# A decoder block on eight cores: first phase reordered, weight casts moved, gains of the output weights spread, squares in pieces, last pair's output projection two units later

## Chip, cores and metric

The kernel runs on the 8 cores of one Trainium2 chip; each core computes 4096 of the 32768 rows with the same program. The metric is the device time of the slowest core in microseconds (us). Engines are named as in the profile: PE (TensorE), DVE (VectorE), ACT (ScalarE), POOL (GpSimd), SP (the queue that issues most DMAs).

## The reference

One hybrid layer: a dilated attention of 12 heads beside a gated chunk mixer of 4 groups, then a squared-ReLU MLP.

```python
def reference(x, norm1_g, w_in, ...):
    h = x
    hn = rms_norm(h, norm1_g[l])
    proj = hn @ w_in[l]                      # q, k, v (768 each), u, z (256 each)
    attn = mixture_of_dilations(q, k, v, slopes)   # windows 128/1, 512/4, 2048/16
    gmlp = chunked_spatial_gating(u, z, ...)       # gelu, layer norm, 128 x 128 causal mix
    mixed = concat([rms_norm(attn, attn_out_g), rms_norm(gmlp, gmlp_out_g)])
    h = h + mixed @ w_out[l]
    hn = rms_norm(h, norm2_g[l])
    h = h + square(relu(hn @ w_ff1[l])) @ w_ff2[l]
    return rms_norm(h, final_norm_g)
```

d_model is 1024, d_ff 4096, the sequence 8192, the batch 4. A core holds half a sequence and reads 2048 rows before it (the halo) for keys and values.

## The kernel before

All order is written by hand: each engine runs its own program (`sp_program`, `pool_program`, `pe_program`, `act_program`, `dve_program`), and semaphores tie them. There are three phases.

**First phase** (`for J in range(15)`, four steps `i` each). 48 tiles of 128 rows of x come in, 4 to a group; group j is of kind j % 3 (0 and 1: own rows, 2: halo). For tile n, SP loads `xt` (L508 to L509, four buffers, tile n+4 is asked for at step n), ACT takes its sum of squares (`norm_x`, L1097 to L1101, three tiles ahead), DVE scales it (`scale_x`, L1295, two ahead), PE transposes it (`transpose_x`, L843), and ACT or DVE copies it out (`evac_x`). For an own group, PE makes u and z of the group before (`uz`, L865) and, three iterations later, its v tiles (L886, 8 tiles of 384 columns); for a halo group it makes 6 k tiles (L880) and 8 v tiles in one iteration. The k and v tiles rotate over two PSUM banks (2 and 3); even ones are emptied by ACT, odd ones by DVE (`evac_h`). SP stores a group's v to the DRAM scratch `vrs` with `store_v`, at the head of the next iteration, between two loads of x. An own group also goes through gelu (ACT L1110, which changes the function table), a layer norm (ACT, DVE, POOL), a 128 x 128 mix on PE (`mix`, L899, banks 0 and 1) and a gate (POOL `gate_shift` L729, `gate` L736). POOL's queue holds, between these, eight casts of w_ff1 from DRAM to DRAM in bf16 (`w1s`, L779, 1 MB written each), one per iteration from J = 4.

**Attention phase**: 12 pairs P of 24 units (`SLOTS`): scores on PE (`qk`, L994), exp on ACT (L1170), ALiBi weights on DVE (`bias`, L1420, bf16), P V on PE (L1021), accumulation on DVE (L1446, L1448, from PSUM). The next pair's q and k projections (L931) fill PE's slots. POOL's queue has the casts of w_ff2 (`w2s`, L816). In pair 7 `mixT[0]` is loaded; in pair 8 ACT multiplies the eight slices of w_out by their gains (`fold_gain`, L1189, from `wof`, loaded by `load_wof`); after pair 9's casts POOL squares mixT[0] (`square_attn`, L753, one instruction of 128 x 4096), and after pair 10 mixT[1]. In pair 11, units 4 to 13, the first output projections of tile 0 run (`prologue_items`: "oa" and "og" L948, transposes "th" L954; each adds its result on DVE L1393 to `h1`, which holds the residual rows `x_res`), and units 16 to 23 carry the first eight FF1 tiles (L968).

**MLP phase**: 8 tiles T of 512 rows, FF1 (L968), relu on ACT (L1218), square on POOL (L760), FF2 (L1054); the next tile's output projection fills in.

The functions that the change touches:

## Time and profile before

| | us |
|---|---|
| median of 3 runs (1931.02 to 1944.0) | 1937.01 |
| the profiled execution | 1934.94 |
| its span, core 6, the slowest | 1933.9 |
| first transposition to last v tile | 13.0 to 396.2 |
| first exp of pair 0 / of pair 11 | 408.9 / 842.2 |
| last exp | 917.7 |

A view's times are us from the span's start on core 6. "Busy" adds up an engine's instructions; idle time before an instruction is put down to whoever released it. PEclk is the granted TensorE clock (1.00 is 2.4 GHz, half of it 1.2 GHz). Iteration J of the first phase starts where its first transposition starts on PE.

### The profile page before, as it was taken

Reading aid. Unit: us, or ns where it says so; the run is one execution under the profiler, and the core shown is the slowest. Engines: PE = TensorE matmul, PEld = TensorE weight load, DVE = VectorE, ACT = ScalarE, POOL = GpSimd, SP = SyncE. Lnnn points to the kernel's source line nnn. Section 1 sums busy time; section 2 is a strip of 40 time slices with the busy share of each in tenths; the row PEclk is TensorE's granted clock in tenths of the full one; section 3 lists DMA queues with packets and bytes.
Section 4 is the critical chain, followed back from the end, with each engine's and each line's share of the span. In section 5 each row is a group of like instructions: output and inputs, shape, how many; then the busy total and the mean of one; then the engine's idle time right before and its main releaser. Section 6 shows DMA issues by size and latency. Waiting matters only on the chain.

```text
span 1933.9 us, 33630 instructions; the slowest of 8 cores (1917.7 to 1933.9 us)
## 1 busy us (share of the span) xinstructions
PE 1746.4 (90%) x11460; PEld 911.7 (47%) x11460; DVE 869.2 (45%) x1226; ACT 876.6 (45%) x1517; POOL 424.9 (22%) x357
## 2 busy tenths in 40 slices
PE   3677876899999997887899999999999999999997
PEld 2344544556556654544444444444444444444443
DVE  3545554348999997988412303214123032140102
ACT  4544453258999998875412313313223032131221
POOL 1212111200000000110322423314234133142330
PEclk9798998999999999998999999999999999999999
DMA  9585856256766577642635464356552643555433
GB/s 214 131 144 141 137 155 123 64 126 150 171 154 144 121 177 176 155 123 65 219 120 183 155 229 152 121 186 228 168 183 108 228 159 134 187 208 180 135 128 114
DMA packets 184132, 299.46 MB, mean 155 GB/s; under 512 B 115360, under 2 KB 134176, under 8 KB 174112
## 3 DMA queue, kind: packets, MB, share of 16 engines
q1 hardware_dynamic: 178176, 265.29, 43.1%
q0 software_dynamic: 5792, 32.02, 11.5%
q8 instruction: 98, 1.61, 0.4%
q14 instruction: 66, 0.54, 0.1%
HBM read 288.40 MB, written 57.67 MB: 179 GB/s over the span
## 4 chain that ended last, share of the span: by engine, by line
PE 68%; ACT 12%; issue 8%; DMA 7%; DVE 4%; ACTq 0%; SPq 0%; DVEq 0%
PE ps L1054 23%; PE ps L968 22%; ACT P L1170 6%; PE ps L948 6%; PE ps L886 5%; PE ps L931 4%; DMA xt<-x_halo 3%; PE ps L1021 2%; DMA xt<-x_own 2%; PE ps L994 2%; ACT acc L1178 2%; PE ps L865 1%; PE ps L880 1%; PE ps L954 1%; ACT junkx L1097 1%
## 5 line engine op out<-in xcount | busy, mean ns | idle before, releaser
L968 PE MATMUL ps<-hn2T,W1b 128*128 128x512 bf16 x2048 | 456.6, 380 | 2.3 <-ACT rl L1218 2.3
L1054 PE MATMUL ps<-W2b,aT 128*128 128x512 bf16 x2048 | 443.3, 379 | 0.0
L760 POOL TENSOR_TENSOR aT<-rl 128x512 bf16<-128x512 f32 x256 | 273.8, 1081 | 529.4 <-ACT rl L1218 529.2
L1054 PEld LDWEIGHTS ps<-W2b,aT 128*128 128x128 bf16 x2048 | 200.4, 98 | 241.6
L968 PEld LDWEIGHTS ps<-hn2T,W1b 128*128 128x128 bf16 x2048 | 199.3, 98 | 240.9 <-issue 5.5
L1170 ACT ACTIVATE P<-ps 128x1024 bf16<-128x1024 f32 x288 | 283.5, 1023 | 32.0 <-PE ps L994 30.7
L1218 ACT ACTIVATE rl<-ps 128x512 f32<-128x512 f32 x256 | 151.3, 597 | 275.7 <-PE ps L968 232.8
L1461 DVE TENSOR_TENSOR h<-h,ps 128x512 f32<-128x512 f32 x64 | 44.0, 688 | 508.8 <-PE ps L1054 508.8
L1224 ACT ACTIVATE junkc<-h 128x512 bf16<-128x512 f32 x64 | 40.3, 630 | 402.8 <-DVE h L1461 396.1
L1420 DVE TENSOR_TENSOR P<-P,wt 128x1024 bf16<-128x1024 bf16 x288 | 205.1, 712 | 24.7 <-ACT P L1170 24.1
L1021 PE MATMUL ps<-P,vaug 128*128 128x128 bf16 (+1 forms) x1920 | 178.9, 233 | 18.7 <-DVE acc L1448 12.9
L931 PE MATMUL ps<-hnT,wqk 128*128 128x512 bf16 x768 | 184.3, 385 | 0.0
L1021 PEld LDWEIGHTS ps<-P,vaug 128*128 128x128 bf16 x1920 | 134.7, 99 | 73.1 <-issue 33.6
L994 PE MATMUL ps<-qT,kT 64*128 64x128 bf16 (+1 forms) x1920 | 123.8, 240 | 21.8 <-ACT P L1170 20.3
L1448 DVE TENSOR_TENSOR acc<-acc,ps 128x512 f32<-128x512 f32 x192 | 130.2, 678 | 14.9 <-PE ps L1021 13.8
L948 PE MATMUL ps<-wo,mixT 128*128 128x512 bf16 x512 | 126.9, 393 | 9.0 <-DVE h L1393 9.0
L886 PE MATMUL ps<-wv,hnT 128*128 128x384 bf16 x512 | 93.1, 340 | 28.0 <-ACT vst L1116 28.0
L1393 DVE SCALAR_TENSOR_TENSOR h<-ps,ra,h 128x512 f32<-128x512 f32 x64 | 48.0, 750 | 142.4 <-PE ps L948 139.1
L931 PEld LDWEIGHTS ps<-hnT,wqk 128*128 128x128 bf16 x768 | 68.4, 98 | 83.3 <-issue 9.0
L753 POOL TENSOR_TENSOR sq<-mixT 128x4096 bf16<-128x4096 bf16 x8 | 56.1, 7016 | 188.2 <-DMA mixT<-mixs 171.7
L994 PEld LDWEIGHTS ps<-qT,kT 64*128 64x128 bf16 x1920 | 70.4, 123 | 55.6 <-issue 33.4
L1455 DVE TENSOR_TENSOR att<-acc,rec 64x512 bf16<-64x512 f32 x96 | 72.3, 753 | 39.7 <-ACT rec L1182 36.5
(95 smaller groups left out, 1447.2 us busy)
## 6 DMA issues: line engine op xcount, KB each, us to landing
W1b<-w1s SPq DMA_DIRECT2D x64, 1024.0 KB, 8.7
W2b<-w2s SPq DMA_DIRECT2D x128, 512.0 KB, 7.2
vaug<-vrs SPq DMA_DIRECT2D x36, 512.0 KB, 6.2
xt<-x_own SPq DMA_DIRECT2D x32, 512.0 KB, 8.6
h<-x_res SPq DMA_DIRECT2D x32, 512.0 KB, 7.4
out<-ot SPq DMA_DIRECT2D x32, 512.0 KB, 6.3
vrs<-vst SPq DMA_DIRECT2D x12, 768.0 KB, 5.9
xt<-x_halo SPq DMA_DIRECT2D x16, 512.0 KB, 8.5
```

The lines of the kernel that those rows point to most:

```text
L760: gp.tensor_tensor(out=aT[:, f, :], in0=rl[n % 2][:], in1=rl[n % 2][:], op=ALU.mult).then_inc(aT_done, 1)
L886: i = pe.matmul(ps[:, 2 + h % 2, 0:384], lhsT=rows.rearrange("p (n r) -> p r n", r=4)[:, k[2], :], rhs=wv[:, k[3], c, :], start=c == 0, st ...
L931: i = pe.matmul(ps[:, bk, :], lhsT=wqk[P % 2][:, kk, c, :], rhs=src[:, c, t * 512:(t + 1) * 512], start=c == 0, stop=c == 7)
L948: i = pe.matmul(ps[:, bk, :], lhsT=mixT[T % 2][:, c, b * 128:(b + 1) * 128], rhs=wo[:, c, half * 512:(half + 1) * 512], start=c == cs[0], ...
L968: m = pe.matmul(ps[:, bk, :], lhsT=W1b[w1_buf(n)][:, c, cc * 128:(cc + 1) * 128], rhs=hn2T[T % 2][:, c, :], start=c == 0, stop=c == 7)
L994: m = pe.matmul(ps[:, sA + hh, col:col + 128 * nq], lhsT=kv[psl, r, kb, :], rhs=queries(qT[P % 2][psl, :], d, r, qb - hb, nq), start=True, ...
L1021: m = pe.matmul(ps[:, 4 + U % 2, o:o + nq * 128], lhsT=vb[:, sec, x:x + 128], rhs=P2[U % 4][:, hh, col:col + 128 * nq], start=first, stop= ...
L1054: m = pe.matmul(ps[:, blk, :], lhsT=aT[:, f, blk * 128:(blk + 1) * 128], rhs=W2b[n % NW2][:, cc, :], start=g == 0 and cc == 0, stop=g == 7 ...
L1170: act.activation(out=P2[U % 4][:], in_=ps[:, sA:sA + 2, :], func=AF.Exp).then_inc(exp_done, 1)
L1218: act.activation(out=rl[n % 2][:], in_=ps[:, bk, :], func=AF.Relu).then_inc(relu_done, 1)
L1420: v.tensor_tensor(out=pv4, in0=pv4, in1=wt[wb][:, :, pi, :].unsqueeze(2).broadcast_to([128, 2, 2, 256]), op=ALU.mult).then_inc(bias_done, 1)
L1448: v.tensor_tensor(out=dst, in0=dst, in1=src, op=ALU.add).then_inc(acc_done, 1)
```

## The change

First phase: 14 iterations; own groups' v tiles are made earlier (`OWN_V`: the first in J = 2, two in the place of three iterations' delay for the rest), in halo groups v comes before k, k and v tiles use three banks (1, 2, 3), x has five buffers and is asked for five tiles ahead, the mix is cut in two halves on bank 0 and runs one iteration later (`mixed`), gelu stands behind the step's evacuations and `z_rs` a step later. The casts of w_ff1 come in halves; eight halves (w1s 0 to 3) stay in J = 4 to 11, the other eight go in front of those of w_ff2 in the attention phase, two casts to a pair in all 12. w_v is loaded ahead of w_k. Attention phase: `wof` loads and `fold_gain` are spread over pairs 6 to 9; `mixT[1]` and the first two loads of W1b move from pair 9 to 10; `square_attn` is eight instructions of 128 x 512, the second one behind pair 11's casts; the output projections of pair 11 begin at unit 6.

```diff
-        if J - 4 in GG_IX:
-            return [v(J - 4)[2 * i:2 * i + 2] for i in range(4)]
+    OWN_V = dict(zip([J for J in range(2, 14) if J - 1 in GG_IX or J == 13], GG))
+            t = v(J - 1) + [("k", J - 1, m) for m in range(6)]
+            return [t[0:4], t[4:8], t[8:11], t[11:14]]
+        if J in OWN_V:
+            return [v(OWN_V[J])[2 * i:2 * i + 2] for i in range(4)]
-        bank = 2 + h % 2
+        bank = 1 + h % 3
-            if k >= 4:
-                items += prologue_items(0, k - 4)
+            if k >= 6:
+                items += prologue_items(0, k - 6)
+    FOLD_AT = {(7 + i // 3, 4 + i % 3 * 8): i for i in range(8)}
-    CASTS = [[2 * P, 2 * P + 1] for P in range(5)] + [[5 + P] for P in range(5, 11)] + [[]]
+    CASTS = [("w1", 4 + i // 2, i % 2) for i in range(8)] + [("w2", i, 0) for i in range(16)]
...  sp_program
-            if a >= 4:
-                sp.wait_ge(ss_done, a - 3)
-                sp.wait_ge(xs_done, a - 3)
+            if a >= 5:
+                sp.wait_ge(ss_done, a - 4)
+                sp.wait_ge(xs_done, a - 4)
-                if n + 4 < 48:
-                    load_x_tile(n + 4)
+                if n + 5 < 48:
+                    load_x_tile(n + 5)
-                load_wof(0)
-                load_wof(1)
+            if P == 8:
+                load_wof(4)
             if P == 9:
+                load_wof(7)
+            if P == 10:
                 sp.wait_ge(wo_done, 8)
                 sp.dma_start(out=mixT[1][:], in_=mixs[1])
                 issue_w1(0, 0)
                 issue_w1(0, 1)
+            if 6 <= P < 9:
+                load_wof((0, 2, 5)[P - 6])
+            if 6 <= P < 9:
+                load_wof((1, 3, 6)[P - 6])
...  pool_program
-            gp.tensor_tensor(out=sq[:], in0=mixT[T % 2][:], in1=mixT[T % 2][:], op=ALU.mult)
+            for c in range(8):
+                gp.tensor_tensor(out=sq[:, c, :], in0=mixT[T % 2][:, c, :], in1=mixT[T % 2][:, c, :], op=ALU.mult)
+        def cast(what, i, half):
+            if what == "w1":
+                if half == 1:
+                    gp.wait_ge(w1s_out[i], 16)
+                gp.dma_start(out=w1s[i, :, 4 * half:4 * half + 4, :], in_=w_ff1[i, :, 4 * half:4 * half + 4, :])
-                gp.dma_start(out=w1s[J - 4], in_=w_ff1[J - 4])
+                cast("w1", (J - 4) // 2, J % 2)
-            if j is not None:
-                z_center(j)
-                gate_shift(j)
-                gate(j)
+            if mixed(J) is not None:
+                gate_shift(mixed(J))
+                gate(mixed(J))
+            if gated(J) is not None:
+                z_center(gated(J))
-            for i in CASTS[P]:
-                gp.wait_ge(bias_done, P * 24 + 14 + 5 * (i - CASTS[P][0]))
+            for i in range(2):
+                gp.wait_ge(bias_done, P * 24 + 14 + 5 * i)
+                cast(*CASTS[2 * P + i])
...  act_program
-                if j is not None and i == 0:
-                    gelu(j)
+                if n < 48 and n % 2 == 0:
+                    evac_x(n)
                 if n + 3 < 48:
                     norm_x(n + 3)
-                if n < 48 and n % 2 == 0:
-                    evac_x(n)
-                if j is not None and i == 0:
-                    z_square(j)
-                if j is not None and i == 1:
-                    z_rs(j)
                 for k in h_tiles(J)[i]:
                     if HT_IX[k] % 2 == 0:
                         evac_h(k)
+                if j is not None and i == 0:
+                    gelu(j)
+                    z_square(j)
+                if j is not None and i == 2:
+                    z_rs(j)
-            if P == 8 and k >= 8 and k % 2 == 0:
-                fold_gain(k // 2 - 4)
+            if (P, k) in FOLD_AT:
+                fold_gain(FOLD_AT[(P, k)])
```

PE in the first halo group (J = 3), from its first transposition (L843) on, before:

```order
L843 MATMUL ps<-ident,xs_91 128x128 x8
L880 MATMUL ps<-hnTh_106,wk 128x512 x32
L843 MATMUL ps<-ident,xs_92 128x128 x8
L880 MATMUL ps<-hnTh_106,wk 128x512 x16
L886 MATMUL ps<-wv,hnTh_106 128x384 x8
L843 MATMUL ps<-ident,xs_93 128x128 x8
L886 MATMUL ps<-wv,hnTh_106 128x384 x32
L899 MATMUL ps<-zn,wsT 128x2x64 x8
L843 MATMUL ps<-ident,xs_91 128x128 x8
L886 MATMUL ps<-wv,hnTh_106 128x384 x24
```

And now, from the same place (L872) on:

```order
L872 MATMUL ps<-ident,xs_91 128x128 x8
L915 MATMUL ps<-wv,hnTh_106 128x384 x32
L929 MATMUL ps<-zn,wsT 128x2x64 x4
L872 MATMUL ps<-ident,xs_92 128x128 x8
L915 MATMUL ps<-wv,hnTh_106 128x384 x32
L929 MATMUL ps<-zn,wsT 128x2x64 x4
L872 MATMUL ps<-ident,xs_93 128x128 x8
L909 MATMUL ps<-hnTh_106,wk 128x512 x24
L872 MATMUL ps<-ident,xs_91 128x128 x8
L909 MATMUL ps<-hnTh_106,wk 128x512 x24
```

The eight v tiles (L915) now stand ahead of the six k tiles (L909), and the mix (L929) is two halves at the end of a step, where it was one block (L899) ahead of a transposition.

POOL between the gates of groups 0 and 1 and the fourth cast of w_ff1, before:

```order
L721 TENSOR_TENSOR guz_102<-guz_102,mean 128x4x256 [waits mean_done,zsq_done]
L729 TENSOR_TENSOR mb<-mb,bb 128x1024 [waits lngm_done]
L736 TENSOR_TENSOR gmn<-mb,guz_102 128x1024 [waits addb_done,uz_mm]
L779 DMA w1s<-w_ff 32x16384 [waits ss_done] x2
L721 TENSOR_TENSOR guz_101<-guz_101,mean 128x4x256 [waits mean_done,zsq_done]
L729 TENSOR_TENSOR mb<-mb,bb 128x1024 [waits lngm_done]
L736 TENSOR_TENSOR gmn<-mb,guz_101 128x1024 [waits addb_done,uz_mm]
L779 DMA w1s<-w_ff 32x16384 [waits ss_done]
```

And now:

```order
L740 TENSOR_TENSOR guz_102<-guz_102,mean 128x4x256 [waits mean_done,zsq_done]
L787 DMA w1s<-w_ff 128x2048 [waits ss_done]
L748 TENSOR_TENSOR mb<-mb,bb 128x1024 [waits lngm_done]
L755 TENSOR_TENSOR gmn<-mb,guz_102 128x1024 [waits addb_done,uz_mm]
L787 DMA w1s<-w_ff 128x2048 [waits ss_done,w1s_out0]
L740 TENSOR_TENSOR guz_101<-guz_101,mean 128x4x256 [waits mean_done,zsq_done]
L787 DMA w1s<-w_ff 128x2048 [waits ss_done]
L748 TENSOR_TENSOR mb<-mb,bb 128x1024 [waits lngm_done]
```

Before, two casts of 1 MB stood in a row behind a gate (L736); now each is a half (128x2048) and other work stands between any two.

POOL at the last pair, before:

```order
L747 DMA wt_79<-wtab 128x1536 [waits bias_done]
L816 DMA w2s<-w_ff 16x16384 [waits bias_done,w2s_out7]
L753 TENSOR_TENSOR sq<-mixT_120 128x4096 [waits mixT_in1,fill_mm]
L760 TENSOR_TENSOR aT<-rl_145 128x512 [waits relu_done]
L760 TENSOR_TENSOR aT<-rl_146 128x512 [waits relu_done]
```

And now:

```order
L792 DMA w2s<-w_ff 16x16384 [waits bias_done,w2s_out4]
L792 DMA w2s<-w_ff 16x16384 [waits bias_done,w2s_out5]
L792 DMA w2s<-w_ff 16x16384 [waits bias_done,w2s_out6]
L792 DMA w2s<-w_ff 16x16384 [waits bias_done,w2s_out7]
L773 TENSOR_TENSOR sq<-mixT_121 128x512 [waits mixT_in1,fill_mm]
L773 TENSOR_TENSOR sq<-mixT_121 128x512 x7
L780 TENSOR_TENSOR aT<-rl_146 128x512 [waits relu_done]
```

The square of mixT[1] followed the cast of pair 10; now it stands behind the two casts of pair 11, in eight pieces, ahead of the squares of relu.

## Rows read from the trace of the kernel before

**Rows 1.** Stretches of core 6: us, busy us of each engine, clock, DMA, GB/s

```profile
45.30:71.40 26.10, 14.70 (x72) 7.58 (x73) 16.81 (x23) 15.14 (x28) 2.97 (x3) 0.70 0.87 205
71.40:105.50 34.10, 25.62 (x154) 14.52 (x153) 16.37 (x20) 17.53 (x32) 7.44 (x3) 0.90 0.21 70
105.50:126.70 21.20, 19.71 (x138) 12.62 (x137) 13.58 (x16) 9.53 (x23) 6.62 (x4) 1.00 0.96 149
126.70:163.30 36.60, 22.00 (x145) 13.29 (x144) 16.86 (x21) 15.29 (x29) 1.90 (x1) 0.86 0.63 144
343.00:375.00 32.00, 26.28 (x140) 14.15 (x138) 10.55 (x15) 9.93 (x14) 6.60 (x3) 0.89 0.14 50
385.80:396.20 10.40, 10.40 (x66) 7.22 (x64) 3.12 (x5) 1.92 (x4) 0.00 (x0) 1.00 0.85 202
...
670.90:708.60 37.70, 36.19 (x385) 22.45 (x384) 34.74 (x56) 36.23 (x49) 1.57 (x3) 1.00 0.76 184
708.60:757.70 49.10, 39.12 (x405) 23.86 (x404) 36.39 (x58) 43.76 (x56) 2.11 (x4) 0.97 0.69 162
757.70:804.50 46.80, 37.42 (x369) 22.30 (x367) 40.50 (x55) 37.55 (x50) 8.06 (x3) 0.93 0.67 170
...
1000.00:1934.00 934.00, 919.18 (x4571) 424.81 (x4568) 206.12 (x272) 227.86 (x536) 282.15 (x230) 1.00 0.49 170
```

**Rows 2.** The chain of waits, 60 to 330 us: start, us, what

```profile
114.57 26.79 DMA xt<-x_halo
...
296.25 26.17 DMA xt<-x_halo
```

**Rows 3.** DMA from 0 to 400 us: a queue's share; issues, KB, us to landing

```profile
q0 software_dynamic: 2400, 14.45, 29.5%
...
xt<-x_own SPq DMA_DIRECT2D x32, 512.0 KB, 8.6
...
w1s<-w_ff POOLq DMA_DIRECT2D x8, 1024.0 KB, 17.4
...
wqk<-w_qk POOLq DMA_DIRECT2D x2, 512.0 KB, 15.4
```

**Rows 4.** Timeline of PE, first phase: start, us, work [idle before <-releaser]

```profile
122.36 1.89 PE L865 MATMUL ps<-wuz,hnT 128*128 128x512 bf16 x8
124.08 2.76 PE L886 MATMUL ps<-wv,hnT 128*128 128x384 bf16 x16
...
348.86 7.07 PE L880 MATMUL ps<-hnTh,wk 128*128 128x512 bf16 x32 [0.92 <-ACT hst L1116]
359.79 9.30 PE L886 MATMUL ps<-wv,hnTh 128*128 128x384 bf16 x40 [3.86 <-ACT hst L1116]
```

**Rows 5.** Timeline of ACT in the last halo group

```profile
345.13 1.91 ACT L1110 ACTIVATE guz<-guz 128x2048 f32<-128x2048 f32 x1
...
357.32 1.28 ACT L1129 ACT_TABLE_LOAD   x1 [5.84 <-DVE var L1345]
```

**Rows 6.** Timeline of ACT in the ninth pair

```profile
744.13 1.15 ACT L1189 ACTIVATE wo<-wof,gcol 128x1024 bf16<-128x1024 f32 x1 [3.18 <-DMA wof<-w_out]
```

**Rows 7.** Timeline around the two squares of mixT in the attention phase

```profile
781.87 7.03 POOL L753 TENSOR_TENSOR sq<-mixT 128x4096 bf16<-128x4096 bf16 x1
782.32 7.14 DVE L1455 TENSOR_TENSOR att<-acc,rec 64x512 bf16<-64x512 f32 x1 [0.35 <-ACT rec L1182]
...
853.33 1.01 PE L1021 MATMUL ps<-P,vaug 128*128 128x256 bf16 x6 [5.03 <-DVE acc L1448]
854.30 0.68 DVE L1420 TENSOR_TENSOR P<-P,wt 128x1024 bf16<-128x1024 bf16 x1
...
863.69 3.48 PE L948 MATMUL ps<-wo,mixT 128*128 128x512 bf16 x8 [3.65 <-DVE h L1393]
867.89 1.90 PE L948 MATMUL ps<-wo,mixT 128*128 128x512 bf16 x8
...
917.88 1.32 DVE L1420 TENSOR_TENSOR P<-P,wt 128x1024 bf16<-128x1024 bf16 x1
```

More of the change, by code:

```diff
@@ L236, in build_program @@
     gconst_in = [sem("gconst_in%d" % i) for i in range(5)]
-    xt_in = [sem("xt_in%d" % i) for i in range(4)]
+    xt_in = [sem("xt_in%d" % i) for i in range(5)]
     ss_done, rs_done, xs_done, xtr_done = sem("ss_done"), sem("rs_done"), sem("xs_done"), sem("xtr_done")
@@ L303, in gated, with mixed @@
         return J - 2 if J - 2 in GG_IX else None
+    def mixed(J):
+        return J - 3 if J - 3 in GG_IX else None
     def row_tile(j):
@@ L529, in store_gate @@
             sp.dma_start(out=mixs[row_tile(j), :, 6:8, :], in_=gst[:]).then_inc(gst_out, 16)
+        load_x_tile(0)
         sp.dma_start(out=g1bc[:], in_=g1_d).then_inc(g1_in, 16)
-        for a in range(4):
+        for a in range(1, 5):
             load_x_tile(a)
@@ L662, in sp_program @@
                 load_v(3 * P + 3)
-            if P == 8:
-                for i in range(5, 8):
-                    load_wof(i)
+            if 6 <= P < 9:
+                load_wof((1, 3, 6)[P - 6])
             if P + 1 < 6:
@@ L871, in h_tile @@
             kind, r = group(j)
-            if k[0] == "k" and k[2] == 0:
+            if kind == 2 and k == ("v", j, 0, 0):
                 group_wait(pe, j)
-            if h >= 2:
-                h_left(pe, h - 2)
+            if h >= 3:
+                h_left(pe, h - 3)
             if k[0] == "k":
@@ L984, in qk @@
             if U == 0:
-                pe.wait_ge(lngm_done, 8)
-            if U == 1:
-                h_left(pe, len(HT) - 2)
-                h_left(pe, len(HT) - 1)
+                pe.wait_ge(lngm_done, 16)
+                for i in range(3):
+                    h_left(pe, len(HT) - 3 + i)
             if U >= 2:
@@ L1056, in ff2 @@
                 m.then_inc(ff2_mm, 1)
-        for J in range(15):
+        for J in range(14):
             if J == 2:
@@ L1061, in pe_program @@
             for i in range(4):
-                if i == 3 and gated(J) is not None:
-                    mix(gated(J))
                 if J < 12:
@@ L1071, in pe_program @@
                     h_tile(k)
-        for k in PRE:
+                if i < 2 and mixed(J) is not None:
+                    mix(mixed(J), i)
+        for k in PRE[:4]:
+            fill(k)
+        transpose_g(GG[7])
+        for k in PRE[4:]:
             fill(k)
@@ L1236, in act_program @@
         norm_x(2)
-        for J in range(15):
+        for J in range(14):
             j = gated(J)
@@ L1475, in dve_program @@
         scale_x(1)
-        for J in range(15):
+        for J in range(14):
+            j = gated(J)
             for i in range(4):
@@ L1482, in dve_program @@
                     evac_x(n)
+                if i == 0 and J - 4 in GG_IX:
+                    evac_gate(J - 4)
                 if J - 1 in GG_IX:
```

119 lines of the change are left out of this document (60 added, 59 removed).

## The prediction

> **What bounds the kernel now.** I read the stretches first, to find where PE is idle; then the chain of waits in the worst of them; then the DMA view and the timelines, for what stands behind each wait. In the MLP phase PE is busy 919.18 of 934 us at clock 1.00 [rows 1]; nothing can be won there, and the change alters only the form of a POOL square. The first phase and four places of the attention phase are left.
>
> In the first phase v tiles and transpositions take PE's time, but from J = 3 on (71.4 us) to the last v tile (396.2 us) it spends 324.8 us on work that I price below at 222. Three kinds of iteration show it [rows 1]. An own group with its loads in time takes 21.2 us (J = 4; J = 7 and 10 are within 0.1 us of it). An own group just after that takes 36.6 (J = 5; 8 and 11 are alike), for nearly the same work. A halo group takes 34.1 (J = 3), and still 32.0 at J = 12, when no x is left to load and the DMA share is 0.14.
>
> The chain of waits explains the second kind: a load of x takes 26.79 us and a later one 26.17, with a third like them between [rows 2], where the median is 8.6 [rows 3]. Such a load is issued at 114.57, about a microsecond behind two 1 MB casts of w_ff1 which POOL had held back until a gate was done and then issued in a row. ACT normalises tiles in order ahead of its evacuations, so one late tile stops PSUM from being emptied, and PE stops. Halo groups show another stall: in J = 12 ACT stands 5.84 us before `z_rs`, waiting for DVE's variance [rows 5], with an evacuation queued behind it, and PE is idle 3.86 us for that evacuation; the first tiles after it run at half clock, five v tiles in 9.30 us [rows 4] where eight take 10.40 [rows 1].
>
> In the attention phase an ordinary pair takes 37.7 us, ACT busy 36.23 and PE 36.19. Pair 8 takes 49.1 and pair 9 takes 46.8 [rows 1]. Pair 11 has two stalls that are named below.
>
> **First phase, by iteration.** Prices on PE at full clock: u/z of a tile 1.72 us (122.36 to 124.08), a k tile 7.07 / 4 = 1.77 [rows 4], a v tile 10.40 / 8 = 1.30 [rows 1]. Of J = 4's 21.2 us, 4 x 1.72 + 8 x 1.30 = 17.3 are tiles; 2.7 are four transpositions, the mix and the gate's transposition (my estimate, of some 0.45 each) and about 1.2 idle. So an own group's floor is 20.0, a halo group's 6 x 1.77 + 8 x 1.30 + 2.1 = 23.1, and J = 12's, without transpositions, 21.3.
>
> The change takes away both causes. The eight casts become sixteen halves of which eight stay, one per iteration and with a gate between, so none stands in a burst: the transfers of POOL's queue take 29.5% of 400 us for 14.45 MB, 8.2 us of the sixteen engines per MB [rows 3], and some 4.2 MB, 34 us of service, leave the phase. x has one more tile of lead: the load behind `store_v` is needed three steps (about 14 us) later, not two, against a median landing of 8.6. `z_rs` moves a step later, gelu behind the evacuations, and a third bank lets PE run a tile further. What stays is that gelu, with its table loads and the square, holds ACT for 1.91 + 2 x 1.28 + some 1 us, and the norm behind it 2: 7.5 us (gelu and a table load from [rows 5]; the square and the norm estimated as like them in size), against 5.6 us that three banks cover (a transposition and four tiles of 1.30). I take 2 us of wait in each halo group and 1.5 for the half clock after it.
>
> Sum from J = 3: three halo groups at 23.1 + 3.5 = 26.6, say 26.5: 79.5. Six own groups at 22.5 (J = 4's 21.2, and 1.3 each for a load that still comes late): 135. J = 12: 25. J = 13: 8 x 1.30 and a mix, 11. J = 14, 10.40 us of v tiles [rows 1], is gone, because group 0's tiles run in J = 2. There PE is busy 14.70 of 26.1 us at clock 0.70 and DMA is the limit (share 0.87) [rows 1]; the v tiles go beside that, and the wait for the mix is gone. I give J = 2 24 us instead of 26.1. Together 79.5 + 135 + 25 + 11 + 24 = 274.5 against 26.1 + 324.8 = 350.9: **76 us less**. Bounds: at the floor of every iteration 221.5 + 24, that is 105 less; if own groups behind a halo group stay near 31 and halo groups near 30, 40 less. Halves could also be no cheaper than whole casts: a POOL load of 512 KB in the new shape (w_qk, 128x2048) takes 15.4 us, a 1 MB cast 17.4 [rows 3]. That is in the lower bound.
>
> A rule speaks against cutting the casts. The Trainium skill (DMA: Bandwidth & Descriptors, "Measured (HBM→SBUF, 128 partitions, SWDGE, issued from GpSimd)") says to batch transfers to 1 MiB or more for three quarters of the peak. By it the eight halves left in the phase would cost more per byte, and the 34 us above would be smaller; with none of it left the sum would be at most 1840 + 34 = 1874. But the two casts of 1 MB each, which stand in a row ahead of the 26.79 us load in the order of before, are just what it advises.
>
> **Attention phase, four terms.**
>
> Gains (`fold_gain`). Eight ACT instructions of 1.15 us [rows 6] and two waits for `wof`, the longer 3.18 us [rows 6], make pair 8 11.4 us longer. Spread 3, 3, 2, with loads 12 units ahead or more, the waits go, and each pair has 37.7 - 36.23 = 1.5 us of idle ACT. If all of it serves, 8 x 1.1 - 3 x 1.5 = 4.3 us stay and 7.1 are won; if none, 9.2 stay and 2.2 are won. I take 5.
>
> Square of mixT[0]. One POOL instruction of 7.03 us; a DVE multiply that begins inside it takes 7.14 [rows 7] and the pair is 9.1 us over. Cut in eight of 0.88 us, each can delay a DVE multiply of SBUF operands. The nearest row is `bias` beside POOL's 1 us squares of relu: 1.32 us against 0.68 [rows 7] where POOL is idle, so 0.64 more. Five such in the window of its pieces are 3.2 us, and DVE is idle 37.7 - 34.74 = 3.0 us in a pair [rows 1]. Between 0 and all of 9.1 to win I take 6. The Trainium skill (SBUF — State Buffer, "Who interferes with whom") says that such a multiply contends with a POOL instruction reading SBUF, and the later one is blocked until the earlier ends: the 7.14 us agree, and by it no single wait is over a piece's length.
>
> Square of mixT[1]. It stalled PE 5.03 us at 853.33 [rows 7], and some 0.9 at half clock. Now it runs at units 16 to 20 of the last pair, beside the first FF1 tiles, and POOL's squares of relu queue behind it; the relu of a tile needs POOL's square of the tile two before, so ACT could stand about 1 us, DVE 1 more. Win 4, between 0 and 6.
>
> Projection two units on. PE stands 3.65 us at 863.69 for the residual rows on DVE, and the eight matmuls then take 3.48 us at half clock, not 1.90 [rows 7]: 5.2. The loads were also late because SP stood behind the attention store that the square had delayed. Two units later both are covered. Against it, the last transposition now stands one unit, not three, ahead of the first FF1 tile: 0 to 1.5 us of wait. Win 4, between 2 and 5. Sum of the four: **19 us**, bounds 4 and 27.
>
> Costs taken as nothing: POOL's casts in all twelve pairs, because pairs 0 to 4 had two each before and pair 3 or 4 took 37.7 like pair 7 with one; the cover is that a v load has 8 units (12.6 us) to land. The moved W1b loads have a pair of time.
>
> **Sum.** 1934.94 - 76 - 19 = **1840 us**, from the profiled execution, which is 2.1 us under the median.
>
> **Rivals.**
> 1. DMA still sets the pace of x. For it: share 0.96 in J = 4, and in J = 2 the limit; the new shape of casts may be no cheaper. Against it: in J = 12 there is no load at all and 10.7 us are lost over the floor. First phase 40 less, attention 19: 1876. Chance 0.20.
> 2. PE's floor nearly everywhere, because the third bank hides gelu and every load is in time: 105 taken as 100 and 20 less, 1815. Chance 0.10.
> 3. The pieces hold DVE as one: POOL issues them without a gap, so DVE gets no turn. The 7.14 us come back at pair 9 and 5 at the end of pair 11, where relu's squares are delayed too: 10 to 12 more than forecast, 1851. For it: one engine with nothing between. Against: DVE's 1.32 us, one wait and then its turn. Chance 0.08.
> 4. Slower than before: the extra casts make each v load of the attention phase late. There are 36; each must come (76 + 19) / 36 = 2.6 us past its cover, so landing over 12.6 + 2.6 = 15.2 us, before the gain is used up; at 16 us, 3.4 each, 122 us are lost: 1962. The 26.79 us load shows that bursts can do it; the equal pairs with two casts speak against. A page agrees with the direction: the Trainium skill (SBUF — State Buffer, "Who interferes with whom") says that a DMA issued by POOL can be starved while DVE holds the shared port. Chance 0.03.
> 5. The phases do not gain because a wait takes over at the seam (the last group's store, gate and bias table all fall in the 23 us before the first exp): 60 us of the 76 lost and more, around 1920. Chance 0.04.
>
> The forecast itself has 0.55, with a range of its own of 1824 to 1860.
>
> **How the numbers follow.** Forecast, 2, 3 and 1 are all more than 1% (19 us, about what a measurement of this kernel can tell) under 1937: 0.93. Within 1%: the better of 5 and some of 4, 0.04. Slower: 0.03. The range takes in the forecast, rivals 2 and 3 at its ends and most of rival 1: 1812 to 1886.
>
> **What would show it.** Right: J = 5, 8, 11 near 22 us with no x load over 15 us in the chain; halo groups near 26; last v tile near 320 us; pairs 7 to 9 at 39 to 41 us; no DVE instruction over 2 us in pair 9; no wait of PE over 2 us at the first output projection. Wrong: a load of x still on the chain for 20 us; the first exp more than 14 us behind the last v tile; ordinary pairs above 38.5 us; relu waiting on POOL for over 3 us in the last pair.

## Result and profile after

| | us |
|---|---|
| before, median of 4 runs beside it | 1938.18 |
| after, median of 4 runs (1863.01 to 1871.18) | 1867.84 |
| ratio, 95% interval | 0.9637 [0.9595, 0.9679] |
| first exp: before core 6, after core 2 (the slowest of each) | 408.9, 322.7 |
| last exp, the same cores | 917.7, 853.0 |
| from the last exp to the end, mean of 8 cores | 1014.1, 1016.5 |

The kernel is 70 us faster (64 between the two profiled executions, 1934.94 and 1870.66, of which the forecast was 95). Medians and ratios here and below leave out executions in which the cores of a die ran markedly longer at a lower clock. The first phase gave 86 us where 76 were forecast. The attention phase, first to last exp, was to become 19 us shorter and became 21.5 longer (508.8 to 530.3; 16.1 in the mean of the cores). The 1840 forecast was 28 us too low: the attention phase lost that and the first phase's extra gain besides.

Stretches of core 2, after (us, busy us of PE, PEld (weight loads), DVE, ACT, POOL, then clock, DMA share, GB/s). The first five are J = 1 to 5, then J = 12, then pairs 8, 9, 10 and 11:

```profile
23.20:46.90 23.70, 11.71 (x68) 6.26 (x70) 9.78 (x11) 10.49 (x24) 2.12 (x4) 1.00 0.93 225
46.90:66.70 19.80, 18.93 (x131) 12.17 (x131) 15.07 (x25) 16.02 (x31) 3.49 (x4) 1.00 0.89 218
66.70:97.40 30.70, 25.08 (x152) 14.47 (x152) 20.05 (x24) 17.20 (x31) 7.09 (x4) 0.94 0.39 102
97.40:117.40 20.00, 19.89 (x143) 13.07 (x144) 15.74 (x18) 9.76 (x22) 6.15 (x3) 1.00 0.87 232
117.40:136.90 19.50, 19.39 (x136) 12.63 (x136) 15.30 (x20) 15.49 (x28) 2.40 (x2) 1.00 0.85 177
...
274.60:298.20 23.60, 21.50 (x121) 12.23 (x121) 13.06 (x15) 9.54 (x13) 6.56 (x3) 1.00 0.25 84
...
648.90:689.70 40.80, 35.57 (x380) 22.44 (x385) 34.98 (x57) 39.33 (x52) 2.10 (x4) 1.00 0.75 171
689.70:729.40 39.70, 34.31 (x360) 21.54 (x365) 34.75 (x54) 38.26 (x51) 7.25 (x7) 1.00 0.69 158
729.40:779.70 50.30, 40.67 (x380) 24.55 (x385) 37.50 (x58) 37.27 (x49) 7.01 (x8) 0.86 0.70 169
779.70:853.00 73.30, 53.51 (x470) 31.11 (x475) 61.82 (x79) 43.12 (x69) 13.20 (x14) 0.86 0.34 90
```

Against [rows 1]: every own group is at PE's floor (20.0, 19.5; PE busy 19.89 and 19.39 of it, where J = 5 had 22.00 of 36.6). Halo groups are at 29 to 31, not at the 26.5 forecast. Pairs 8 and 9 lost their peaks; pair 10 has a new one of 50.3.

DMA of core 2 from 322 to 570 us (q0 is POOL's queue and its share; issues, KB, median us to landing):

```profile
q0 software_dynamic: 2730, 10.93, 36.1%
w1s<-w_ff POOLq DMA_DIRECT2D x8, 512.0 KB, 9.7
wqk<-w_qk POOLq DMA_DIRECT2D x6, 512.0 KB, 14.1
...
mixs<-att SPq DMA_DIRECT2D x4, 512.0 KB, 8.4
```

And the kernel before, 409 to 656, as far behind its first exp:

```profile
q0 software_dynamic: 2080, 11.27, 26.9%
w2s<-w_ff POOLq DMA_DIRECT2D x12, 512.0 KB, 5.8
wqk<-w_qk POOLq DMA_DIRECT2D x6, 512.0 KB, 11.1
...
mixs<-att SPq DMA_DIRECT2D x5, 512.0 KB, 5.0
```

For about as many MB the queue's transfers now take 36.1% of the stretch, not 26.9, and casts, q and k weights and the store of `att` land 3 to 4 us later. The 512 KB v loads don't: 6.2 us, and 6.3 before. These two cores are near the ends of what the eight show: the queue's share is 26.9 to 30.4% before and 31.5 to 37.2% after, the median landing of the `att` store 5.0 to 5.7 us before and 5.9 to 8.8 after. The number of casts doesn't explain it: pairs 0 to 4 have two casts of 512 KB each in both kernels. Their form differs (halves of w_ff1 now, pieces of w_ff2 before), and so does how far apart the cores stand.

PE and then ACT in the first halo group, after (start, us, work [idle before <-releaser]):

```profile
80.55 1.47 PE L915 MATMUL ps<-wv,hnTh 128*128 128x384 bf16 x8 [2.83 <-ACT vst L1148]
92.28 5.30 PE L909 MATMUL ps<-hnTh,wk 128*128 128x512 bf16 x15 [2.24 <-DVE hst L1336]
```

```profile
72.44 1.28 ACT L1142 ACT_TABLE_LOAD   x1
73.73 1.93 ACT L1142 ACTIVATE guz<-guz 128x2048 f32<-128x2048 f32 x1
...
77.98 1.28 ACT L1131 ACT_TABLE_LOAD   x1
```

The 5.84 us in which ACT stood for a variance [rows 5] are gone. The run of gelu and its two table loads stays, and PE's 2.83 us is for the evacuation behind it.

Waits of DVE for the store of `att` in the attention phase, core 2 (who <- for whom: us in total, times, longest), and the two at the heads of pairs 2 and 3:

```profile
DVE att L1486 <- DMA mixs<-att: 26.5, 9, 5.4
```

```profile
413.74 0.68 DVE L1486 TENSOR_TENSOR att<-acc,rec 64x512 bf16<-64x512 f32 x1 [3.62 <-DMA mixs<-att]
455.17 0.68 DVE L1486 TENSOR_TENSOR att<-acc,rec 64x512 bf16<-64x512 f32 x1 [4.17 <-DMA mixs<-att]
```

`att` has one buffer. At a pair's head DVE may not write it before the store of the pair before has landed. These waits are 11.8 to 26.5 us in all by core; before they were 1.7 to 4.7, and none over 1.6.

Pair 10, then the end of pair 11, on core 2:

```profile
723.14 11.19 POOL L773 TENSOR_TENSOR sq<-mixT 128x512 bf16<-128x512 bf16 x8
730.47 1.52 DVE L1486 TENSOR_TENSOR att<-acc,rec 64x512 bf16<-64x512 f32 x1
734.28 0.60 POOL L760 DMA_DIRECT2D wqk<-w_qk  x1
742.16 2.72 PE L961 MATMUL ps<-hnT,wqk 128*128 128x512 bf16 x6 [3.56 <-DMA wqk<-w_qk]
745.93 0.68 DVE L1486 TENSOR_TENSOR att<-acc,rec 64x512 bf16<-64x512 f32 x1 [5.41 <-DMA mixs<-att]
746.58 1.34 SPq L615 DMA_DIRECT2D W1b<-w1s  x2
768.89 1.01 PE L1050 MATMUL ps<-P,vaug 128*128 128x128 bf16 x8 [2.74 <-DMA vaug<-vrs]
...
837.34 8.03 POOL L773 TENSOR_TENSOR sq<-mixT 128x512 bf16<-128x512 bf16 x8
839.82 9.08 DVE L1451 TENSOR_TENSOR P<-P,wt 128x1024 bf16<-128x1024 bf16 x1
845.33 3.03 POOL L780 TENSOR_TENSOR aT<-rl 128x512 bf16<-128x512 f32 x3
846.45 0.60 ACT L1250 ACTIVATE rl<-ps 128x512 f32<-128x512 f32 x1 [2.77 <-POOL aT L780]
851.22 1.01 PE L1050 MATMUL ps<-P,vaug 128*128 128x128 bf16 x8 [4.21 <-DVE acc L1479]
```

The two squares went differently. Between the eight pieces of the first, DVE got its turns: no instruction of it took over 1.52 us, and the pieces 11.19 together. The pieces of the second ran without a gap in 8.03 us, and a DVE multiply beside them took 9.08, more than the 7.14 of the undivided square [rows 7]. It outlasted the square because three squares of relu followed without a gap (845.33 to 848.36): the multiply, begun 2.49 us into the square, ended at 848.90, half a microsecond behind the last of them. Both patterns are so on all eight cores.

### The profile page after: what moved, and what is told of

The parts are those of the page before. It is cut to its first block, busy times and chain, and to the rows that moved or that the text cites. A ratio compares the mean times of both kernels' runs of the same rounds, so it can differ in the third digit from the quotient of the medians.

```text
span 1869.6 us, 33535 instructions; the slowest of 8 cores (1847.1 to 1869.6 us)
## 1 busy us (share of the span) xinstructions
PE 1721.4 (92%) x11254; PEld 913.1 (49%) x11460; DVE 879.9 (47%) x1234; ACT 880.4 (47%) x1517; POOL 438.6 (23%) x421
## 3 DMA queue, kind: packets, MB, share of 16 engines
q1 hardware_dynamic: 178176, 265.29, 44.6%
## 4 chain that ended last, share of the span: by engine, by line
PE 74%; ACT 8%; DMA 7%; issue 7%; DVE 3%; POOL 1%; ACTq 0%; DVEq 0%; SPq 0%; POOLq 0%
PE ps L1083 24%; PE ps L998 23%; PE ps L978 6%; PE ps L915 6%; PE ps L961 4%; ACT P L1202 4%; PE ps L894 3%; PE ps L1050 3%; DMA wqk<-w_qk 2%; PE ps L909 2%; PE ps L1023 2%; DMA mixs<-att 2%; DMA xt<-x_own 1%; ACT acc L1210 1%; PE ps L872 1%
## 5 line engine op out<-in xcount | busy, mean ns | idle before, releaser
L1451 DVE TENSOR_TENSOR P<-P,wt 128x1024 bf16<-128x1024 bf16 x288 | 206.4, 717 | 11.1 <-ACT P L1202 10.3
L1050 PE MATMUL ps<-P,vaug 128*128 128x128 bf16 (+1 forms) x1920 | 181.0, 234 | 26.5 <-DVE acc L1477 15.6
L961 PE MATMUL ps<-hnT,wqk 128*128 128x512 bf16 x689 | 180.7, 396 | 19.9 <-DMA wqk<-w_qk 11.3
L978 PE MATMUL ps<-wo,mixT 128*128 128x512 bf16 x489 | 122.3, 389 | 8.4 <-DVE h L1424 6.6
L773 POOL TENSOR_TENSOR sq<-mixT 128x512 bf16<-128x512 bf16 x64 | 67.4, 1089 | 172.7 <-DMA mixT<-mixs 172.7
L1486 DVE TENSOR_TENSOR att<-acc,rec 64x512 bf16<-64x512 f32 x96 | 68.2, 710 | 59.9 <-ACT rec L1214 32.5
L915 PE MATMUL ps<-wv,hnT 128*128 128x384 bf16 x512 | 88.3, 326 | 0.0
## 6 DMA issues: line engine op xcount, KB each, us to landing
xt<-x_halo SPq DMA_DIRECT2D x16, 512.0 KB, 10.5
```

Of the source, the lines that this page charges most:

```text
L915: i = pe.matmul(ps[:, 1 + h % 3, 0:384], lhsT=rows.rearrange("p (n r) -> p r n", r=4)[:, k[2], :], rhs=wv[:, k[3], c, :], start=c == 0, st ...
L961: i = pe.matmul(ps[:, bk, :], lhsT=wqk[P % 2][:, kk, c, :], rhs=src[:, c, t * 512:(t + 1) * 512], start=c == 0, stop=c == 7)
L978: i = pe.matmul(ps[:, bk, :], lhsT=mixT[T % 2][:, c, b * 128:(b + 1) * 128], rhs=wo[:, c, half * 512:(half + 1) * 512], start=c == cs[0], ...
L1050: m = pe.matmul(ps[:, 4 + U % 2, o:o + nq * 128], lhsT=vb[:, sec, x:x + 128], rhs=P2[U % 4][:, hh, col:col + 128 * nq], start=first, stop= ...
L1451: v.tensor_tensor(out=pv4, in0=pv4, in1=wt[wb][:, :, pi, :].unsqueeze(2).broadcast_to([128, 2, 2, 256]), op=ALU.mult).then_inc(bias_done, 1)
```

## Experiments

Letters of theories count within one expectation. All times of pairs below are means over the eight cores of one profiled run, in us (a pair runs from its first exp to that of the next, pair 11 to the last exp), and each kernel has its ratio to the kernel before with the 95% interval (after: 0.9637 [0.9595, 0.9679]). The medians are from different chips, on which the kernel before took 1932 to 1945 us, so kernels are compared by their ratios. The table is worked out from each core's exp times:

| kernel | first exp | pairs 1 to 5 | pairs 7 to 9 | pair 10 | pair 11 | median us |
|---|---|---|---|---|---|---|
| before | 404.3 | 191.1 | 132.8 | 37.7 | 73.9 | 1938.18 |
| after | 321.9 | 206.9 | 121.6 | 48.2 | 73.6 | 1867.84 |
| y6_beforecasts | 374.2 | 202.7 | 133.7 | 40.2 | 74.5 | 1927.53 |
| y4_fullcasts | 330.0 | 194.1 | 122.2 | 40.9 | 70.7 | 1862.62 |
| x1_rows | 319.8 | 199.3 | 121.8 | 48.4 | 73.6 | 1864.94 |
| x2_w2first | 319.6 | 196.6 | 122.7 | 49.6 | 73.1 | 1862.51 |
| x3_wholesq | 319.8 | 202.6 | 126.8 | 44.9 | 72.7 | 1877.53 |
| x4_proj4 | 321.4 | 198.0 | 121.5 | 48.3 | 76.8 | 1870.26 |
| x5_fold8 | 320.2 | 199.1 | 131.8 | 42.2 | 74.3 | 1871.73 |
| x6_wqk | 320.7 | 198.4 | 124.9 | 44.7 | 72.7 | 1869.25 |
| x7_att2 | 321.6 | 195.0 | 121.6 | 47.9 | 73.0 | 1859.66 |
| x8_both | 321.0 | 199.9 | 128.3 | 44.3 | 72.9 | 1868.35 |
| y1_best | 321.6 | 189.8 | 128.3 | 40.6 | 74.5 | 1860.01 |
| z1_mid | 332.4 | 191.0 | 128.6 | 40.5 | 71.7 | 1867.90 |

Pairs 1 to 5 vary from run to run: after, x3, x4 and x5 have the same code there and took 206.9, 202.6, 198.0 and 199.1. A difference under some 9 us in that column says nothing alone.

**The form of the w_ff1 halves** (x1_rows), and their place (x2_w2first).

```diff
-                gp.dma_start(out=w1s[i, :, 4 * half:4 * half + 4, :], in_=w_ff1[i, :, 4 * half:4 * half + 4, :]).then_inc(w1s_out[i], 16)
+                gp.dma_start(out=w1s[i, 64 * half:64 * half + 64], in_=w_ff1[i, 64 * half:64 * half + 64]).then_inc(w1s_out[i], 16)
```

```diff
-    CASTS = [("w1", 4 + i // 2, i % 2) for i in range(8)] + [("w2", i, 0) for i in range(16)]
+    CASTS = [("w2", i, 0) for i in range(16)] + [("w1", 4 + i // 2, i % 2) for i in range(8)]
```

> The changed kernel with its half casts of w_ff1 cut by partitions (64 whole rows of 16 KB, one stretch of DRAM) instead of by columns (128 rows of 8 KB), the form that the casts of w_ff2 have. Theory A (the shape of the moved casts slows all DMA in pairs 1 to 3): the casts land in 6 to 8 us instead of 8 to 11, pairs 1 to 3 fall from 41 to 44 us to under 40, the time falls by 6 to 12 us. Theory B (the attention phase's DMA bursts are late whatever the shape, since the cores now stand closer together in time): pairs 1 to 3 stay at 40 to 44 us, pairs 4 and 5 too, and the time stays within 4 us of 1868.

> The changed kernel with the sixteen casts of w_ff2 ahead of the eight halves of w_ff1 in the attention phase. Theory A (shape): pairs 1 to 5 go back to 38 to 39 us, and the slow pairs move to 8 to 11, where nothing is stored of k, so at most half of the 22 us over comes back: 1850 to 1860. Theory B: pairs 1 to 5 stay at 40 to 44 us because the casts there weigh the same, 1865 to 1872.

0.9646 [0.9609, 0.9683] and 0.9634 [0.9595, 0.9673]. Rows land a half in 8.4 us, not 9.7, on the slowest core of each. Pairs 1 to 5 are 8 and 10 us shorter than after, about what chance gives; the direction is the expected one, and neither run alone shows it. All the kernels together say more. Where pairs 0 to 4 carry w_ff2's casts, pairs 1 to 5 take 191.1, 194.1 and 196.6 (before, y4, x2); where they carry w_ff1's halves, 198.0 to 206.9 (after, x1, x3, x4, x5, y6). Whether it is the form or the cores' nearness to each other, no run separates.

**Squares whole** (x3_wholesq): `square_attn` one instruction again, at the new places.

> The changed kernel with each square of mixT as one instruction again, at its new place. Theory of the prediction (a piece lets DVE in between): pair 9 gets 5 to 7 us longer than its 39.7 us, pair 11 some 4 us, so 8 to 12 us slower overall. Rival (the pieces only move the cost: POOL alternates with DVE for about 11 us, and the load of q and k weights queued behind them comes late in pair 10): pair 9 longer by 6, but pair 10 shorter by 3 to 4 because that load is issued earlier; overall 2 to 6 us slower.

0.9703 [0.9662, 0.9745]. DVE in pair 9 of its slowest core, beside the undivided square (7.03 us from 724.13):

```profile
724.76 6.95 DVE L1450 TENSOR_TENSOR P<-P,wt 128x1024 bf16<-128x1024 bf16 x1
```

Pair 9 is 4.6 dearer, but pair 10 3.3 cheaper, because the weights of pair 11 leave POOL's queue 7.0 us behind the square's start, not 11.1. The pieces moved most of their gain's price one pair on. In pair 11 the undivided square, with relu's squares behind it, held a multiply for 8.07 us on this core, where the pieces hold it for 9.08, and the pair is 0.9 shorter.

**Projections back at unit 4** (x4_proj4): `if k >= 4: items += prologue_items(0, k - 4)`.

> The changed kernel with the last pair's projections back at unit 4. Prediction's theory: PE stands 3 to 4 us for the residual rows at the first projection and runs at half clock after, so 2 to 5 us slower. Rival (the residual rows are early now that no square delays the attention store, and the shift only took away slack ahead of the first FF1 tile): no wait there, 0 to 3 us faster.

0.9667 [0.9634, 0.9700]. Pair 11 76.8 against 73.6: the two units are worth 3.2. The wait that the prediction named is back: on core 2 PE stands 4.60 us for DVE's `h` at 786.50 and the eight matmuls then take 3.57; after, that wait is 1.20.

**Gains back in pair 8, mixT[1] and W1b at pair 9** (x5_fold8).

```diff
-    FOLD_AT = {(7 + i // 3, 4 + i % 3 * 8): i for i in range(8)}
+    FOLD_AT = {(8, 8 + 2 * i): i for i in range(8)}
...
-            if P == 10:
```

> The changed kernel with all eight gain multiplications back in pair 8, their loads in pairs 7 and 8, and mixT[1] and the first two W1b loads back at the head of pair 9. If spreading won 5 us, as predicted: pairs 7 to 9 together 5 us longer than 121.6 us (mean over the cores), pair 8 at 47 to 48. Theory C (pair 10 is 10 us over because three loads of 2.5 MB stand at its head with a late load of q and k weights and the attention store): pair 10 falls from 48 to about 43 us. So the total is about 1868, within 4 us either way; if C is wrong, pair 10 stays at 48 and the total is 5 us slower.

0.9673 [0.9641, 0.9706]. Pair 7 37.7, pair 8 52.3, with one load of `wof` waited for 8.56 us (core 1); pairs 7 to 9 are 10.2 longer and pair 10 is 6.0 shorter. Beside the added casts the old places of gains and loads cost 10 more in these three pairs, and 6 less in pair 10. The run changes both, so what the gains' place alone is worth isn't shown; part of pair 9 (41.8 against 39.7) is the square's pieces without a gap on three cores (46.0 to 46.8 there).

```profile
683.90 1.15 ACT L1221 ACTIVATE wo<-wof,gcol 128x1024 bf16<-128x1024 f32 x1 [8.56 <-DMA wof<-w_out]
```

**q and k weights nearly a pair earlier** (x6_wqk), **a second buffer for att** in pairs 1, 3, 5, 7 (x7_att2), and both (x8_both).

```diff
+            if P < 10:
+                load_weights(P + 2)
...
-                load_weights(P + 1)
```

```diff
-                v.wait_ge(att_out, 16 * P)
+                v.wait_ge(att_out[att_ix(P)], 16 * ATT_FREE[P])
...
-            v.tensor_tensor(out=att[nps, ch * 512:(ch + 1) * 512],
+            v.tensor_tensor(out=att_buf(P)[nps, ch * 512:(ch + 1) * 512],
```

> The changed kernel with the load of the q and k weights of pair P+2 at the head of pair P, ahead of that pair's casts, instead of behind the casts of pair P (so nearly a pair earlier; same bytes). Theory C: the wait for wqk in pair 10 goes (3.6 us and half clock after it) and the attention store and the bias table land faster at a pair's head: pair 10 at 43 to 45 us, pairs 1 to 5 together 3 to 8 us less than about 202: 1855 to 1862. Rival (total DMA load, not its place, sets the lateness): pairs 1 to 5 unchanged, pair 10 at 45: 1863 to 1867.

> The changed kernel with a second buffer for the attention output in pairs 1, 3, 5 and 7, so that DVE's first multiply of pairs 2 to 8 waits no more for the store of the pair before. Theory D (the wait of att for its store, 26.5 us in 9 times, carries the 4 us by which pairs 2 to 5 are over): pairs 2 to 5 fall to 38 to 38.5 us, pair 1 stays at 42 to 43, 8 to 12 us less in all: 1856 to 1860. Rival (PE waits in the same places for wqk and k anyway): pairs 2 to 5 lose 1 us each at most.

> Both edits of the two kernels before (weights a pair earlier, second attention buffer). If C and D both hold: pairs 1 to 5 at 38 to 39 us each, pair 10 at 43 to 45, 1846 to 1854, faster than both kernels. If the two are one and the same cost: no better than the better of the two.

x6 0.9661 [0.9620, 0.9702]: pair 1 39.7 for 42.9 and pair 10 44.7 for 48.2, but pairs 7 to 9 3.3 longer. x7 0.9614 [0.9581, 0.9646]: pairs 3 to 5 take 37.7 on every core, where after has 37.8 to 44.2; with the same buffer they are within 0.2 of it on every core in y1 too. So the wait for the store of att is shown as the cause there. Pairs 1 and 2 stay uneven, so it isn't the only one. x8 0.9663 [0.9622, 0.9704]: the two don't add; pairs 6 to 9 get 9.1 longer than in x7 in all, and pairs 3 to 5 are back at 39.5 to 40.1. The traces name the wait. Between 322 and 725 us PE waits 11.4 to 18.5 us by core for v loads in x8 and 9.4 to 16.0 in x6, and 0 to 4.2 in x7. The weights are no longer waited for in x6 and x8 (up to 7.9 us in x7), but they are asked for beside a group of v loads (405.62 and 405.45 us on core 1 of x8), and the 128 KB pieces of v land there in 9.8 us, not in the 4.6 of x7.

**Only the casts changed in the kernel before** (y6_beforecasts), **and only they changed back in the kernel after** (y4_fullcasts, whose edit is shown; y6 makes the reverse one).

```diff
+    CASTS = [[2 * P, 2 * P + 1] for P in range(5)] + [[5 + P] for P in range(5, 11)] + [[]]
-                cast("w1", (J - 4) // 2, J % 2)
+                gp.dma_start(out=w1s[J - 4], in_=w_ff1[J - 4])
```

> The kernel before with only the casts changed: w_ff1 in halves, eight halves in the first phase, two casts to a pair in all twelve pairs. Theory A (the two 1 MB casts in a row delay the x load, so J = 5, 8, 11 stand): these three fall from 35 to 36.6 us to about 24, the halo groups stay at 32 to 35, the first exp comes 30 to 35 us earlier, and the time is 1900 to 1910 if pairs 1 to 5 stay near 38, 1915 if they rise as in the kernel after (3 us each). Rival B (the order of POOL's queue, the banks and the fifth x buffer did it): J = 5, 8, 11 stay over 30, less than 15 us in the first phase.

> The kernel after with w_ff1's casts whole, all eight in the first phase as before, and w_ff2's alone in the attention phase (two to a pair in pairs 0 to 4, one in 5 to 10). Theory A (casts in the first phase are what x waits for): own groups J = 5, 8, 11 rise from 19.6 to 24 or more and the first exp comes 10 to 30 us later; pairs 5 to 9 fall to 37.7 to 40. Theory B (the new order, with another instruction between any two casts and a fifth x buffer, covers whole casts too): first phase within 5 us of the kernel after, and then the time is 5 to 15 us better than the kernel after, because the eight extra casts no longer stand in the attention phase. Pairs 1 to 4 have two casts either way; if they stay at 40 to 42 the casts are not what lengthens them.

y6 0.9936 [0.9901, 0.9970]. Its stretches J = 4 and 5 (J = 3 takes 34.4):

```profile
102.30:123.50 21.20, 19.70 (x138) 12.64 (x137) 13.57 (x16) 9.53 (x23) 6.65 (x4) 1.00 0.88 178
123.50:147.50 24.00, 20.32 (x146) 13.00 (x145) 16.84 (x21) 15.16 (x29) 1.91 (x1) 1.00 0.64 151
```

J = 5 falls from 36.6 to 24.0 by the casts alone, and halo groups don't change: theory A there. Yet of 30 us before the first exp the attention phase gives 15 back, 11.6 of it in pairs 1 to 5. The casts were the only edit; the cores also stand closer together with it (371.7 to 376.0 at the first exp).

y4 0.9590 [0.9536, 0.9645]. With eight whole casts in the phase, J = 4, 5 and the third halo group on its core 3:

```profile
94.90:114.90 20.00, 20.00 (x145) 13.06 (x144) 15.72 (x18) 9.76 (x22) 6.12 (x3) 1.00 1.08 250
114.90:134.50 19.60, 19.60 (x139) 12.66 (x137) 15.35 (x21) 15.49 (x28) 2.37 (x2) 1.00 0.95 188
203.20:238.20 35.00, 25.62 (x154) 14.92 (x153) 19.05 (x21) 18.08 (x35) 7.59 (x5) 0.90 0.81 161
```

Own groups stay at their floor: the new order covers whole casts too, theory B. The first exp comes 8 us later in the mean, with the time lost in a halo group, and the attention phase is 23 us shorter. Order alone gives 74 us of first phase, casts alone 30, both 82. Part of the 23 can't be put down to the casts: in y4 neighbouring cores entered the attention phase 5 to 13 us apart (below). Pairs 10 and 11 can, as both are shorter on every core (48.2 to 40.9 and 73.6 to 70.7 in the mean) and POOL shows how. Without the second cast of pair 9 the square and, behind it, the weights of pair 11 come earlier (35.4 us into pair 9 on core 3; 44.6 on core 2 of after). Without casts in pair 11 the second square needn't wait for its middle, starts in the pair's first units, and interleaves:

```profile
769.32 10.72 POOL L773 TENSOR_TENSOR sq<-mixT 128x512 bf16<-128x512 bf16 x8 [18.39 <-PE ps L969]
```

**What had won, together** (y1_best): x1, x7, the weights of pair 11 ahead of the square in pair 9, W1b's loads in pair 9, a store of k earlier in pair 0.

> The kernel after with what the other experiments won: the second attention output buffer in pairs 1, 3, 5, 7, casts of w_ff1 in halves by rows, the q and k weights of the last pair asked for ahead of the square in pair 9, the two W1b loads spread over pair 9, and the first store of k one projection earlier in pair 0. If the gains add: pair 1 near 40 (42.9 in the kernel after), pair 2 38.5, pairs 3 to 5 37.7, pair 10 40 to 43 (48.2), in all 1848 to 1853. Rival (they do not add, as the buffer and the earlier q and k weights together did not): pairs 6 to 9 rise by 1 each and the time is 1858 or more.

0.9577 [0.9532, 0.9621]. Pairs 3 to 5 are 37.7 and pair 10 is 40.6 as expected, but pair 9 went from 39.7 to 45.9. POOL, then DVE, there:

```profile
703.39 0.54 POOL L777 DMA_DIRECT2D wqk<-w_qk  x1
703.95 8.01 POOL L790 TENSOR_TENSOR sq<-mixT 128x512 bf16<-128x512 bf16 x8
```

```profile
704.03 8.49 DVE L1470 TENSOR_TENSOR P<-P,wt 128x1024 bf16<-128x1024 bf16 x1
```

The same eight pieces, begun half a microsecond later in DVE's rhythm (0.08 us ahead of a multiply, not 0.63), now hold it for 8.49 us, on all cores.

**Casts between the two** (z1_mid): x7, six whole casts of w_ff1 in J = 4 to 9, two as second casts of pairs 5 and 6, the store of k earlier.

> The kernel after with whole casts of w_ff1, six of them in the first phase (J = 4 to 9) and two as the second cast of pairs 5 and 6, the second attention output buffer in pairs 1, 3, 5, 7, and the first store of k one projection earlier in pair 0. Theory A (casts in the attention phase cost it 2 to 3 us each through slower DMAs, casts in the first phase 1 us each): first exp within 4 us of the kernel after on every core (the two late casts were what made the third halo group 35 us in some cores), pairs 1 to 5 at 39, 38 and three times 37.7, pair 10 near 41, the attention phase 495 to 499 against 523.5, the time 1845 to 1852. Rival B: what the attention phase wins is given back behind it, as in the last two runs, where the MLP phase took 1016 to 1029 us against 1016 to 1017: the time is 1856 or more with the last exp near 825.

0.9621 [0.9559, 0.9684]. Theory A fell. The first exp is at 323 to 338 by core, so the two late casts weren't what lengthened the halo group. The attention phase takes 505.5, not 495 to 499; pairs 3 to 5 and 10 are as expected, but pair 7 takes 47.3 (41.1 after). Its SP and POOL on core 0, and PE:

```profile
597.91 1.80 SPq L607 DMA_DIRECT2D vaug<-vrs  x1
599.76 9.27 SPq L619 DMA_DIRECT2D wof<-w_out  x1
```

```profile
599.43 0.51 POOL L862 DMA_DIRECT2D w1s<-w_ff  x1 [7.67 <-DVE P L1468]
```

```profile
619.13 1.01 PE L1067 MATMUL ps<-P,vaug 128*128 128x256 bf16 x6 [8.11 <-DMA vaug<-vrs]
```

With q and k weights asked for at 599.94, these are four transfers in 2 us, one of them a 1 MB cast: the v load takes 21 us, against 12.6 us of cover. Rival B's mechanism isn't what happened either: the MLP phase, behind the last exp, takes 1014.4 here.

No version that starts from the kernel after differs from it by more than the intervals allow, in either direction; y1, y4 and x7 have the lowest ratios, 0.9577 to 0.9614. What is said above of single pairs rests on the traces, not on the totals.

## Why the prediction was right or wrong

**First phase, 76 forecast, 86 measured: right, two sizes off.** Own groups cost 19.5 to 20.0, not 22.5: the 1.3 us for "a load that still comes late" was not needed, no piece of the chain of waits from 60 to 320 us is a transfer (26.79 and 26.17 in [rows 2]), and that is 16 us more. Halo groups cost 29.1 to 30.7, not 26.5: the 2 us of wait for gelu's run were two waits, 2.83 and 2.24, and the clock falls to 0.94; 10 us less. J = 12 took 23.6 and J = 2 19.8 (46.9 to 66.7), 1.4 and 4.2 under their terms. The reading of the cause was half right: the burst of casts did make the x load late (y6), but the 34 us of service moved out were not what it took. With all casts left in and the order changed, own groups are at the floor as well (y4), and cutting them is worth 8 us there, not 30. The rule that stood against cutting the casts did not bite in this phase: POOL's queue takes 23.3% of the first 322 us for 10.26 MB on core 2, 7.3 us of the sixteen engines per MB, where it was 8.2. In the attention phase it went from 5.9 to 8.2 (from the two views above). What the fifth x buffer, the third bank and the order each give was not tried apart.

**"Costs taken as nothing: POOL's casts in all twelve pairs": the step that failed.** It rested on equal pairs with one cast and two, and named only the v load as what could be late. But the same number of casts did not cost the same: pairs 1 to 4 have two in both kernels, and pairs 1 to 5 became 15.8 us longer. With the casts alone changed in the kernel before (y6) they became 11.6 longer. Three things were behind DMAs. First the store of att, for which DVE waits at the pairs' heads (26.5 us in nine waits on core 2). The second buffer (x7) leaves pairs 1 to 5 at 195.0, 11.9 less than this profile of after and 3.0 to 7.6 less than the other three of the same code; of the 3.9 over the kernel before, pair 1 has 3.0. Then the q and k weights of pair 11 behind the square on POOL's queue (3.56 us of PE; with the whole square they leave earlier and pair 10 is 3.3 shorter, x3), and the v load behind "the moved W1b loads", which "have a pair of time" themselves but stand ahead of it (2.74 us). Pair 10 is 10.5 us longer than before, and y1, which moves both, takes 7.6 of that away. Together 26 us, of a miss that is 35 in the mean of the cores (19 less forecast, 16 more measured); pair 11 is 8 of the rest. That v load was just as late before, but beside the square's stall it cost nothing. Rival 4 had the direction. Its price, landing less 12.6 us of cover, is what z1's pair 7 paid (21 us, 8.11 of wait).

**Gains, 5 forecast, 1.8 won.** Against the kernel before they cost 3.4, 3.1 and 2.0 us in pairs 7 to 9, where pair 8 was 10.3 over. Three gains add three times 1.15: ACT's idle time served almost none of them, which was the worse bound (2.2). But with the extra cast beside it, pair 8 at the old places would have cost more than before, 14.6 over (x5); pairs 7 to 10 together are 4.2 longer there, loads included.

**Square of mixT[0], 6 forecast.** Pair 9 is at 39.7 with two gains in it, so the square costs nothing there and 9.4 are won. Cutting it is not all of that: it also begins 33.4 us into the pair now, not 24.1, and there the whole square costs 4.6 (x3). At the old place the pieces cost 0.7 (y4, 40.4). 3.3 come back in pair 10 through the queue.

**Square of mixT[1], 4 forecast: none.** Pair 11 is 0.3 shorter, of which the projections' two units are 3.2 (4 forecast, x4). So the square costs 2.9 more at its new place than it did at the old one. The place is the larger part: whole at the new place pair 11 takes 72.7 (x3), in pieces in the pair's first units, with no casts in the pair, 70.7 and 71.7 (y4, z1). Even that is no gain of the pieces, by an estimate: 73.9 before, less the projections' 3.2, is 70.7 too. The forecast had "ACT could stand about 1 us, DVE 1 more"; ACT stood 2.77 us for POOL, and one multiply of DVE took 9.08, held by the square and relu's squares in one run. This is rival 3, at one square of the two. The Trainium skill (SBUF — State Buffer, "Who interferes with whom") says that whichever starts first has the port for its whole instruction. I had read it as a bound of one piece per wait. The 1.52 us of pair 9 agree with that; in pair 11 the multiply got no turn between pieces, and waited until POOL's run of eleven instructions ended.

**Signs.** As listed: no x load over 15.2 us in flight after J = 2, last v tile at 309.6 (320 expected), pairs 7 to 9 at 39.7 to 41.1, no DVE instruction over 2 us in pair 9, no wait over 1.20 us at the first projections. Against: halo groups near 30, ordinary pairs over 38.5.

The forecast of 1840 needed both phases. 1867.84 is outside its own range of 1824 to 1860 and inside the wide one of 1812 to 1886, near rival 1's 1876, but not by rival 1's mechanism, since DMA did not set the pace of x. That the total is no further off is luck in part: the first phase's extra 10 us cover a part of what the attention phase lost.

## What to carry to other kernels

List every consumer behind a queue before taking an added or reshaped transfer as free: here it was a store, with one buffer behind it, that broke first. Cutting a POOL instruction into pieces doesn't by itself give DVE its turns; look at the longest DVE instruction beside it after each move. Removing a stall uncovers what was late beside it, so price the pairs behind it too. A transfer moved earlier stands in front of another one: x6 and x8 traded the wait for weights for a wait for v.
